# A two-layer hybrid decoder on eight cores: two first up columns inside the mixer's last iteration, own memory for w_down's second rows, row sums of the modulation moved

### What is the reference?

```python
for l in range(2):                       # D=1024, T=2048, D_FF=2816, per sequence
    mod = silu(c) @ ada_w[l] + ada_b[l]  # shift1, scale1, gate1, shift2, scale2, gate2
    h = rms_norm(x, g1) * (1 + scale1) + shift1
    proj = h @ w_in                      # 2576 columns: pooling, retention, gated linear attention
    y = concat(pool(u), head_rms(retention(q,k,v)) * silu(g), head_rms(gla(q,k,v,alpha)) * silu(g))
    x = x + gate1 * (y @ w_out)
    h = rms_norm(x, g2) * (1 + scale2) + shift2
    u = causal_depthwise_conv3(h @ w_up) + conv_b    # 2 x 2816 columns
    x = x + gate2 * ((silu(u_gate) * u_value) @ w_down)
return rms_norm(x, gf)
```

### What was edited?

1. TensorE computes the first token block (512 tokens) of up columns 0 and 1 inside mixer iteration 15: column 0 after the last statistics of the second norm, column 1 after the pooling product. `pe_up` skips these parts later. The order of the PSUM pairs is changed (`pair(u)`).
2. The second-norm statistics of iterations 12 to 14 (`pe_n2`) move from the iteration's end into the next iteration, behind the scores and the gate logits; ScalarE's `act_n2rs` moves behind its exponentials.
3. In a layer's first half, w_down's row m=1 has memory and a semaphore of its own (`wda`) and is loaded with m=0; before, m=1 and m=2 were loaded once the last up column was done.
4. In layer 0, `pool_am`/`act_am` run during the first 19 gate products of a half; the five that are left come at m=5 of the first half (behind the last scaling of the second norm on VectorE), and in the second half behind the last gate product, ahead of the remaining w_down and w_in loads.
5. At the start, 256 columns of cbt are loaded first, the other 1536 behind w_out; w_in is loaded once the tenth instead of the eighth chunk of ada_w has landed.
6. In the last half, three of the final statistics and outputs come one group later.

```diff
-    PAIR = [ps01, ps23, ps45]
+    PAIR = [ps23, ps01, ps45]
+    def pair(u):
+        return PAIR[u % 88 % 3]
...
+    wda = arena[:, RA:RA + 5632].bitcast(BF16).rearrange("p (j c) -> p j c", j=NJ)
...
     def pool_program():
-        d_cbt.up(e.dma_start(out=cbt, in_=cbt_d), 16)
+        d_cbt.up(e.dma_start(out=cbt[:, 0:256], in_=cbt_d[:, 0:256]), 16)
...
-        e.wait_ge(d_mod32[7].sem, 16)
+        e.wait_ge(d_mod32[1].sem, 32)
...
     def pool_wd(e, r, m):
+        if r % 2 == 0 and m == 1:
+            dst, sem = wda, d_wda
...
+        if l == 0:      # in pool_mixer, behind the loads of w_out
+            d_cbt.up(e.dma_start(out=cbt[:, 256:NCB], in_=cbt_d[:, 256:NCB]), 16)
...
-            for m in range(1 if hf == 0 else 3):
+            for m in range(2 if hf == 0 else 3):
                 pool_wd(e, r, m)
...
-                if l == 0:
-                    pool_am(e, 26 * hf + j)
+                if l == 0 and j < 19:
+                    pool_am(e, 24 * hf + j)
             if hf == 0:
                 e.wait_ge(p_up.sem, 88 * l + 44)
-                for m in range(1, 3):
-                    pool_wd(e, r, m)
+                pool_wd(e, r, 2)
             if r == 1:
...
                 e.wait_ge(p_up.sem, 88); e.wait_ge(g_act.sem, 44)
+                for i in range(43, 48):
+                    pool_am(e, i)
...
-                if r == 0 and m >= 4:
-                    pool_am(e, 18 + m)
+                if r == 0 and m == 5:
+                    e.wait_ge(v_n2.sem, 6)
+                    for i in range(19, 24):
+                        pool_am(e, i)
...
     def pe_mixer(e, l):
         for t in range(-2, 18):
             pe_iter(e, l, t)
-            if 12 <= t < 15:
-                e.wait_ge(a_sgg.sem, 16 * l + t + 2)
-                pe_n2(e, l, t - 12)
...
+        if 13 <= t < 16:      # in pe_iter, behind the gate logits
+            e.wait_ge(a_sgg.sem, 16 * l + t + 1)
+            pe_n2(e, l, t - 13)
...
             if t == 15:
                 pe_n2(e, l, 3)
+                pe_up_first(e, l, 0)
...
             p_pm.up(ins)
+            if t == 15:
+                e.wait_ge(v_y1.sem, 16 * (l + 1))
+                pe_up_first(e, l, 1)
...
+    def pe_up_first(e, l, q):
+        if q == 0:
+            e.wait_ge(a_sgr.sem, 16 * (l + 1)); e.wait_ge(d_wu[44 * l % 3].sem, n_wu(44 * l)); e.wait_ge(g_h2.sem, 2 * l + 2)
+        for k in range(KC):
+            e.matmul(pair(88 * l + q)[:, 0:512], wu[:, 44 * l % 3, k, 128 * q:128 * q + 128], h2t[:, k, :], start=(k == 0), stop=(k == KC - 1))
...
             for tb in range(2):      # in pe_up
+                if hf == 0 and j == 0 and tb == 0:
+                    continue
...
-    ST_AFTER = {2: 0, 3: 1, 4: 2, 6: 3, 10: 4, 12: 5, 19: 6, 25: 7}
-    OB_AFTER = {3: 0, 4: 1, 6: 2, 8: 3, 13: 4, 16: 5, 21: 6, 27: 7}
+    ST_AFTER = {3: 0, 4: 1, 5: 2, 6: 3, 10: 4, 12: 5, 19: 6, 25: 7}
+    OB_AFTER = {4: 0, 5: 1, 6: 2, 8: 3, 13: 4, 16: 5, 21: 6, 27: 7}
...
     def act_iter(e, l, t):
-        if 13 <= t < 16:
-            act_n2rs(e, l, t - 13)
-        if t == 15:
-            act_n2sq(e, l, 3)
         if in_c(t):
...      # both now behind the exponentials of the gate
...
-                if l == 0 and j > 1:
-                    act_am(e, 26 * hf + j - 2)
+                if l == 0 and 1 < j < 21:
+                    act_am(e, 24 * hf + j - 2)
             act_silu(e, 22 * r + 21)
-            if l == 0:
-                act_am(e, 26 * hf + 20)
-                act_am(e, 26 * hf + 21)
...
                 if l == 0:
-                    for i in range(22, 26):
+                    for i in range(19, 24):
                         act_am(e, i)
             elif l == 0:
+                for i in range(43, 48):
+                    act_am(e, i)
```

More of the change, by code:

```diff
@@ L318, in build @@
     d_wd = [Tally(nc, "d_wd_%d" % i) for i in range(3)]
+    d_wda = Tally(nc, "d_wda")
     d_wdx = [Tally(nc, "d_wdx_%d" % i) for i in range(5)]
@@ L358, in n_wd @@
     def n_wd(r, m):
-        return 16 * ((3, 3, 2)[m % 3] * r + m // 3 + 1)
+        before = (3 * r, (0, 2, 5, 7)[r], 2 * r)[m % 3]
+        return 16 * (before + m // 3 + (0 if m % 3 == 1 and r % 2 == 0 else 1))
     def in_t(t): return 0 <= t < 16
@@ L471, in pool_wd @@
     def pool_wd(e, r, m):
-        dst, sem = (wd[m % 3], d_wd[m % 3]) if r < 3 or m < 3 else (wdx[m - 3], d_wdx[m - 3])
+        if r % 2 == 0 and m == 1:
+            dst, sem = wda, d_wda
+        elif r < 3 or m < 3:
+            dst, sem = wd[m % 3], d_wd[m % 3]
+        else:
+            dst, sem = wdx[m - 3], d_wdx[m - 3]
         sem.up(e.dma_start(out=dst.rearrange("p j c -> p (j c)"), in_=w_down[r // 2, m]), 16)
@@ L766, in pe_iter @@
                     o = ps[7][:, 128 * a:128 * a + 128]
+                    if t == 0 and l == 0:
+                        e.wait_ge(d_cbt.sem, 32)
                     if t == 0:
@@ L830, in pe_up @@
             e.wait_ge(v_conv.sem, nn(u - 2))
[L831 to L836, removed]
+            if hf == 0 and u == 88 * l:
+                e.wait_ge(a_n2ln.sem, 8 * l + 4)
+            if hf == 0 and u == 88 * l + 2:
                 e.wait_ge(v_x.sem, 64 * (l + 1)); e.wait_ge(a_pm.sem, 16 * (l + 1))
             for tb in range(2):
+                if hf == 0 and j == 0 and tb == 0:
+                    continue
                 if j == 0 and q == 0:
[L840 to L843, removed]
+                    e.wait_ge(v_n2.sem, 6 * l + 4 * hf + 2 * tb)
                 src = h2t if hf == 0 and tb == 0 else h2[tb]
                 for k in range(KC):
-                    ins = e.matmul(PAIR[u % 3][:, 512 * tb:512 * tb + 512], wu[:, J % 3, k, 128 * q:128 * q + 128],
+                    ins = e.matmul(pair(u)[:, 512 * tb:512 * tb + 512], wu[:, J % 3, k, 128 * q:128 * q + 128],
                                    src[:, k, :], start=(k == 0), stop=(k == KC - 1))
@@ L852, in pe_down @@
         for m in range(8):
-            e.wait_ge(d_wd[m % 3].sem, n_wd(r, m))
-            w = wd[m % 3]
+            if hf == 0 and m == 1:
+                e.wait_ge(d_wda.sem, 16 * (l + 1))
+                w = wda
+            else:
+                e.wait_ge(d_wd[m % 3].sem, n_wd(r, m))
+                w = wd[m % 3]
             if m == 0:
@@ L1015, in act_iter @@
             a_spb.up(e.activation(spb[:, :, 0:48], spb[:, :, 0:48], AF.Ln, bias=onec, scale=1.0))
+        if 13 <= t < 16:
+            act_n2rs(e, l, t - 13)
+        if t == 15:
+            act_n2sq(e, l, 3)
         if st_duo(t - 1) is not None:
@@ L1115, in act_evac @@
         if hf == 0:
-            e.copy(halo[:, :, ch], PAIR[u % 3][:, 1022:1024])
-        a_y.up(e.activation(Y[:, j % 2, q, :], PAIR[u % 3][:, :], AF.Identity, bias=col(("cb", l), ch, 1), scale=col(("cw", l), 88 + ch, 1)))
+            e.copy(halo[:, :, ch], pair(u)[:, 1022:1024])
+        a_y.up(e.activation(Y[:, j % 2, q, :], pair(u)[:, :], AF.Identity, bias=col(("cb", l), ch, 1), scale=col(("cw", l), 88 + ch, 1)))
     def act_am(e, i):
@@ L1362, in dve_conv @@
         u = 2 * J + q; ch = 22 * q + j
-        Yb = Y[:, j % 2, q, :]; P = PAIR[u % 3]
+        Yb = Y[:, j % 2, q, :]; P = pair(u)
         e.wait_ge(a_y.sem, u + 1)
```

### What did one profiled run look like?

How to read it: one execution, slowest core, us unless ns; L and a number is a source line. 1 busy time by engine, 2 the same in 40 slices (tenths; PEclk the granted TensorE clock), 3 DMA queues, 4 the chain that set the end, 5 groups by cost and what they waited for, 6 DMA issues and landing times.

```text
span 1652.6 us, 29105 instructions; the slowest of 8 cores (1639.5 to 1652.6 us)
## 1 busy us (share of the span) xinstructions
PE 1507.1 (91%) x10157; PEld 884.8 (54%) x10240; DVE 1048.6 (63%) x1452; ACT 758.9 (46%) x1201; POOL 724.3 (44%) x573
## 2 busy tenths in 40 slices
PE   0288999999999899999998999998999989999998
PEld 0266777774444344444445677776544434444457
DVE  5365666657777255999325667666777722788744
ACT  3354555663666313666205555656355420445422
POOL 1274333374777443776516433337244441344401
PEclk9999999999999899999999999999999999999999
DMA  9974220015777645676483000002344452644272
GB/s 271 187 202 87 49 40 14 2 28 125 153 153 156 126 104 93 148 144 141 82 148 83 2 2 2 2 2 40 64 77 76 77 95 36 112 81 72 35 171 119
DMA packets 39933, 148.59 MB, mean 90 GB/s; under 512 B 5232, under 2 KB 5488, under 8 KB 37872
## 3 DMA queue, kind: packets, MB, share of 16 engines
q0 software_dynamic: 25968, 90.27, 32.7%
q1 hardware_dynamic: 13392, 54.10, 10.2%
q10 hardware_dynamic: 432, 2.36, 0.4%
HBM read 228.57 MB, written 8.39 MB: 143 GB/s over the span
## 4 chain that ended last, share of the span: by engine, by line
PE 72%; DVE 12%; DMA 6%; issue 5%; ACT 2%; POOL 1%; SPq 0%; DVEq 0%; ACTq 0%; POOLq 0%
PE ps L846 27%; PE ps L652 15%; PE ps L862 11%; PE ps L661 6%; DVE arena L1365 3%; DMA arena<-ada_w 3%; PE ps L922 3%; DVE arena L1368 3%; DMA arena<-w_down 3%; DVE arena L1367 2%; PE ps L779 1%; PE ps L812 1%; PE ps L805 1%; PE ps L647 1%; DVE arena L1258 1%
## 5 line engine op out<-in xcount | busy, mean ns | idle before, releaser
L846 PE MATMUL ps<-arena 128*128 128x512 bf16 x2758 | 607.6, 379 | 5.8 <-DVE arena L1368 1.8
L846 PEld LDWEIGHTS ps<-arena 128*128 128x128 bf16 x2816 | 274.1, 98 | 338.6 <-issue 11.1
L572 POOL TENSOR_TENSOR arena<-arena 128x1024 bf16<-128x1024 f32 x88 | 208.0, 2364 | 268.4 <-ACT arena L1125 268.4
L652 PE MATMUL ps<-arena 128*128 128x384 bf16 (+1 forms) x1792 | 300.6, 320 | 0.1
L1365 DVE SCALAR_TENSOR_TENSOR arena<-ps,arena 128x1023 f32<-128x1023 f32 x176 | 225.0, 1278 | 98.1 <-ACT arena L1117 98.0
L1117 ACT ACTIVATE arena<-ps,arena 128x1024 f32<-128x1024 f32 x176 | 212.3, 1206 | 153.3 <-PE ps L846 153.2
L1368 DVE SCALAR_TENSOR_TENSOR arena<-ps,arena 128x1022 f32<-128x1022 f32 x176 | 224.7, 1277 | 9.4 <-issue 0.2
L862 PE MATMUL ps<-arena 128*128 128x512 bf16 x904 | 206.5, 389 | 15.1 <-DMA arena<-w_down 9.7
L652 PEld LDWEIGHTS ps<-arena 128*128 128x128 bf16 x1792 | 171.9, 100 | 87.7 <-issue 2.3
L1384 DVE SCALAR_TENSOR_TENSOR arena<-ps,arena 128x512 f32<-128x512 f32 (+2 forms) x80 | 50.5, 642 | 227.7 <-PE ps L862 168.3
L862 PEld LDWEIGHTS ps<-arena 128*128 128x128 bf16 x924 | 92.0, 100 | 127.8 <-issue 25.7
(11 more groups left out here) (171 smaller groups left out, 1848.9 us busy)
## 6 DMA issues: line engine op xcount, KB each, us to landing
arena<-w_up POOLq DMA_DIRECT2D x88, 512.0 KB, 5.8
arena<-ada_t SPq DMA_DIRECT2D x48, 512.0 KB, 4.0
arena<-w_down POOLq DMA_DIRECT2D x32, 704.0 KB, 10.5
arena<-w_in POOLq DMA_DIRECT2D x16, 644.0 KB, 21.1
arena<-ada_w SPq DMA_DIRECT2D x16, 512.0 KB, 17.9
arena<-ada_w POOLq DMA_DIRECT2D x32, 256.0 KB, 5.7
outT<-arena SPq DMA_DIRECT2D x7, 1024.0 KB, 4.1
arena<-xT SPq DMA_DIRECT2D x6, 1024.0 KB, 13.7
```

Source lines behind the costliest of these rows:

```text
L572: g_act.up(e.tensor_tensor(actb[:, j, :], Y[:, j % 2, 0, :], Y[:, j % 2, 1, :], ALU.mult))
L652: ins = e.matmul(ps[bank][:, 0:c1 - c0], hT[:, c // 2 % 2, k, 128 * (c % 2):128 * (c % 2) + 128], Win[:, k, c0:c1], start=(k == 0), stop=( ...
L846: ins = e.matmul(PAIR[u % 3][:, 512 * tb:512 * tb + 512], wu[:, J % 3, k, 128 * q:128 * q + 128], src[:, k, :], start=(k == 0), stop=(k == ...
```

### How fast was the old version?

| | |
|---|---|
| time, median of 3 runs | 1656.75 us (1655.96 to 1658.64) |
| the profiled execution's own time | 1653.76 us |
| its span, slowest core | 1652.6 us (cores 1639.5 to 1652.6) |
| granted TensorE clock, mean per core | 0.986 to 0.992 |
| TensorE busy | 1507.1 us, 91% |
| VectorE, ScalarE, GpSimd busy | 1048.6, 758.9, 724.3 us |
| share of TensorE on the chain that ended last | 72% |
| one `pool_am` product on GpSimd (L558, 128x1024) | 2352 ns mean, 48 of them |
| one matmul row of `pe_up` (L846, 128x512) | x2758, 379 ns mean |
| w_up, w_down, w_in loads, issue to landing | 5.8, 10.5, 21.1 us median |

### What did the forecast say?

TensorE was taken to bound the kernel, busy 1507.1 of 1652.6 us. Gains of 26.5 us less 2 lost left about 24, cut to 22 because some waits only shift: 1635 us, range 1627 to 1646.

### Did it help?

The kernel now needs 1.1% less time.

The changed kernel takes 1639.26 us (median of 4 runs, 1638.55 to 1640.19) beside 1656.47 us for the kernel before on the same chip. The ratio is 0.9894, 95% interval 0.9877 to 0.9911: about 17.2 us faster, forecast were 22. The profiled execution spans 1639.0 us on its slowest core (before 1652.6).

The account below looks back on a forecast made before the run.

Parts of the forecast that it names:

- w_down's second rows in memory of their own: Down rows of the first halves: of 9.7 us waiting for w_down all but 0.3 should go, 9 us gained.
- Row sums away from ScalarE's squares and GpSimd's products away from VectorE's scaling: Mostly layer 0's down rows: waits of 4.6 us for squares and 4.4 for scaling shrink, 3.5 us gained each.
- The loads of the second half behind five products: Layer 0's second half: w_down's next load issues late, 4 us of waiting less 2 gained at the last gate product.
- its rival to the other side: Late w_down and w_in loads pile up, layer 1 and mixer-end fills stall: 25 us lost, 1660 us; chance of slower 0.03.
- Two up columns in the mixer's last iteration: Each mixer's end: two runs of eight matmuls from the FFN fill TensorE's idle 4.7 + 3.0 us, 7 us gained.
- Second-norm statistics behind the next scores: Mixer: statistics that waited four times on the swish, 3.8 us, start behind the next scores, 2.5 us gained.
- The start: Kernel start: less cbt ahead of ada_w, but w_in later and cbt's rest returning among modulation columns; net 1 us gained.
- a reserve: Whole kernel: the gain of about 24 us was cut to 22 because some waits will only shift.

### Why was the prediction right in sum and wrong in its parts?

The time fell by 17.2 us to 1639.26 (ratio 0.9894), inside the forecast range, 4 us above the forecast of 1635. The main cause is that TensorE no longer waits in the down rows (the products with w_down that end each half of the FFN) of the first halves: by the median of the eight cores those stages went from 95.8 to 80.3 us in layer 0 and from 86.6 to 80.3 in layer 1, 21.8 us together, and 8.1 of them were handed back in the down rows of layer 0's second half. That the sum came so near is in part luck: one loss was 6.1 us larger than forecast and one group of gains 5.8 us larger, and the two cancel.

- **w_down's second rows in memory of their own: right, 9 us expected, 12 measured.** With that memory taken away again, and all else kept, the kernel stood 12.6 us behind the changed one (1653.76 us beside 1659.21 of the kernel before on that chip), 5.6 us in layer 0's down rows and 6.6 in layer 1's.
- **Row sums away from ScalarE's squares and GpSimd's products away from VectorE's scaling: right, 7 us expected, 11.8 measured** in the down rows of layer 0's first half: with products and row sums back where they were they took 92.1 instead of 80.3 us. One scaling on VectorE had lasted 7.51 us where its like take 400 ns, over the same time in which GpSimd ran three products. This gain and the one above overlap: in these down rows the memory alone gives 3.7 us, the moved products and row sums alone 9.9, both together 15.5.
- **What the forecast of these gains lacked is the slower clock behind a wait.** It took a wait on the chain to be worth its full length, and no more. Before the change, behind a wait of 3.7 us, 43 matmuls took 11.79 us and in the next row 9.44, at a granted clock of 0.50 (1.2 GHz) until about 560 us; the three waits of those down rows, 11.5 us together, cost 16.4 us with the slow matmuls behind them. The page "TensorE: Matmul & The Clock Gate" of the Trainium skill, section "HAM oscillation — how this bites in real kernels", tells of this price for matmul loops that wait on DMA; the traces agree for waits on w_down of 3.1 to 5.7 us, while one of 2.4 us cost nothing beyond its length.
- **The loads of the second half behind five products: mechanism right, size wrong, 2 us net loss forecast, 8.1 measured.** This is the largest mis-sized term. The forecast counted one late load and its wait of 4 us, less 2 us that the last gate product gains (it gained 1.6). But the loads of that stage run nearly without a gap, and its rows of w_down land 11 to 13 us apart where TensorE needs 9.7 us for one. So the whole delay of the first load (issued 24.5 instead of 16.3 us into the stage) came through to the last (landed at 79.9 instead of 71.6 us), and TensorE waited at four rows, 9.8 us in place of 0.3 on the slowest core. With products and row sums back where they were, the stage took 86.5 us. The 8.7 us that the forecast gave a w_down load of the first half is 7.4 in the trace, and does not decide this. What its rival to the other side added, a layer 1 held up by a late w_in, did not come: that mixer took 290.1 us instead of 289.6.
- **Two up columns in the mixer's last iteration: right, 7 us expected, 6.0 found.** Without them the up stages were 2.5 and 3.5 us longer, layer 1's mixer the same, the kernel 6.3 us behind.
- **Second-norm statistics behind the next scores: wrong, 2.5 us expected, nothing gained that can be seen.** Their wait for the swish shrank from 3.8 to 1.9 us, but the one at the next gate logits grew from 5.5 to 7.8; with the columns taken out and the statistics left in their new place, layer 1's mixer took 289.9 us beside 289.6 of the kernel before. The step that failed was to take the end of a wait as a gain without looking at which wait comes next on the same engine.
- **The start (up to the first projection): about right, 1 us net expected, none found** (3.0 us less, and 3.0 more in the first mixer). With the start undone the two stages took 384.0 us against 386.1 on the same chip. The time goes back in the first mixer's wait for ada_w, 4.8 us with the start undone and 9.8 with it changed, mean of the cores; which loads hold those up is open.
- The last stage is 1.4 us longer by its median, which is less than its cores scatter. No run was made on it.

The terms of the forecast summed to 24.5 us, of which 2.5 were taken off as a reserve; the stages give 17.8. Between the two lie one loss 6.1 us larger, a gain of 2.5 us that did not come, 1.0 each in the columns and the start, 1.4 at the end and 0.5 in the second mixer, against 5.8 us that the down rows of the first halves gave beyond the 16 counted.

### What carries over to other kernels?

Price a wait of several microseconds on TensorE with the slow matmuls behind it, 1.5 to 2.7 us here, and work moved off one engine's queue with every load that the same queue issues later. Where a stage's loads run back to back, a late first load costs its whole delay; and what counts is when each row lands, since in one run the loads ended 6.5 us earlier and the stage was as long. Look at all cores before a cause is dropped; one core's waits can say the opposite of their mean. Read waits by stage: a total of 9.7 us that becomes 9.8 can be two different problems.

### What did the runs show of the hardware that was not expected?

- A VectorE instruction of 400 ns took 7.51 us while GpSimd ran three instructions of 2.35 us one behind the other, though it had begun 0.38 us ahead of the first: it ended with the third of them. With the same placement in another kernel it took 7.52 us, with the products behind the scaling 455 ns at most.
- A load of 512 KB by SyncE's queue took 11.8 us at the median of two to land, instead of 3.9, beside the w_down and w_in loads that GpSimd had issued. An engine that computes on such a load and also issues other loads can be held by its own traffic: GpSimd stood 8.06 to 8.6 us there.
- What a wait costs behind it varies. TensorE's granted clock had been low since a wait of 3.94 us (0.55 in the next 2 us), stood at 0.50 during the 3.7 us wait and for some 4.5 us of full work behind it. Over the first 5 us after a wait of 3.55 us in the changed kernel it averaged 0.66 (44 matmuls 11.34 us instead of 9.66). On another core of that kernel, a wait of 2.76 us made 44 matmuls 11.27 us long and one of 2.85 us left them at 9.66.
